# A hybrid attention and MLP layer: where the banded units of the last attention stage stand, and where the last group's second norm is done

### Which function is being tuned?

```python
# x (8, 2048, 1024); one layer, then a final RMSNorm
h = rmsnorm(x, norm_mix_g) * (1.0 + sc1) + sh1
proj = jnp.einsum('bsd,de->bse', h, w_in)                # (B, S, 1440)
y_mla = mla_group(...)   # 8 heads, dense causal, softmax over up to 2048 keys
y_swa = swa_group(...)   # 8 query heads on 2 KV heads, banded: own block of 128 and the one before
x = x + g1 * jnp.einsum('bse,ed->bsd', jnp.concatenate([y_mla, y_swa], -1), w_o)
h = rmsnorm(x, norm_mlp_g) * (1.0 + sc2) + sh2           # the second norm
u = jnp.square(jax.nn.relu(jnp.einsum('bsd,df->bsf', h, w_up)))    # 1024 -> 4096
x = x + g2 * jnp.einsum('bsf,fd->bsd', u, w_down)
return rmsnorm(x, final_g)
```

### What does the change do?

In the last attention stage the banded blocks 0, 1, 2 and 3 stood behind dense heads 4, 6, 8 and 8; now blocks 0 and 1 stand behind head 4, block 2 behind head 6 and block 3 behind head 8. The first stage keeps its order. Apart from this, the second norm of the last group, which was issued in one piece after the first up projection, is issued in five parts ahead of the blocks 3 to 7 of that projection: the sum and the reciprocal root first, then two of its eight column blocks each.

```diff
-                ns = [hp] if 0 < G < NG - 1 else [[], [0], [1], [2, 3]][hp]
+                ns = [hp] if 0 < G < NG - 1 else ([[], [0], [1], [2, 3]] if G == 0 else [[], [0, 1], [2], [3]])[hp]
...
-        def mlp_up(q, G):
+        def mlp_up(q, G, between=()):
             s_, us = q % 2, (q * 4 + G) % 2
             for fc in range(8):
+                if 3 <= fc < 3 + len(between):
+                    between[fc - 3]()
                 b = rotU.next()
...
-        mlp_up(0, 0)
-        for f in c_norm(NG - 1):
-            f()
+        mlp_up(0, 0, c_norm(NG - 1))
```

### What does the profiler show before the change?

The page is one execution under the profiler, slowest core; times in us unless marked ns, Lnnn a source line. Parts: engine busy times, 40 slices in busy tenths (PEclk is TensorE's granted clock), DMA queues, the critical chain, the costliest instruction groups (busy, mean ns, idle before and its releaser), DMA issues.

```text
span 934.1 us, 13035 instructions; the slowest of 8 cores (930.2 to 934.1 us)
## 1 busy us (share of the span) xinstructions
PE 824.3 (88%) x4263; PEld 374.8 (40%) x4263; DVE 415.1 (44%) x673; ACT 507.2 (54%) x750; POOL 171.7 (18%) x182
## 2 busy tenths in 40 slices
PE   2767758887989899998998999999999999999994
PEld 1324323433444344433443444444444444444441
DVE  2263878767566742557733112222111222111566
ACT  3055465777887788885785443223443223445543
POOL 6050212222111110346640000000000000002441
PEclk9769989999999999998999999999999999999997
DMA  9992322433320070209646005230224000000224
GB/s 192 167 167 89 102 46 55 92 85 52 58 46 1 1 168 19 85 12 238 113 75 106 0 1 91 36 55 1 40 51 78 13 1 1 1 1 1 91 91 181
DMA packets 13585, 63.11 MB, mean 68 GB/s; under 512 B 1728, under 2 KB 1984, under 8 KB 9808
## 3 DMA queue, kind: packets, MB, share of 16 engines
q0 software_dynamic: 8192, 36.02, 23.2%
q1 hardware_dynamic: 5328, 26.27, 8.3%
HBM read 89.90 MB, written 8.39 MB: 105 GB/s over the span
## 4 chain that ended last, share of the span: by engine, by line
PE 74%; DVE 8%; ACT 7%; issue 5%; DMA 4%; POOL 1%; DVEq 0%; ACTq 0%; POOLq 0%
PE ps L508 65%; PE ps L1030 5%; PE ps L974 5%; DMA arena<-wada 4%; ACT arena L999 2%; DVE arena L1018 1%; DVE arena L1064 1%; ACT arena L1287 1%; DVE arena L1337 1%; DVE arena L1066 1%; DVE arena L745 1%; ACT arena L512 1%; ACT arena L554 1%; ACT arena L1165 1%; DVE arena L520 1%
## 5 line engine op out<-in xcount | busy, mean ns | idle before, releaser
L508 PE MATMUL ps<-arena 128*128 128x512 bf16 (+3 forms) x3623 | 740.1, 350 | 88.1 <-DMA arena<-wada 23.0
L508 PEld LDWEIGHTS ps<-arena 128*128 128x128 bf16 x3623 | 318.8, 99 | 470.7 <-issue 142.5
L1319 DVE SCALAR_TENSOR_TENSOR arena<-ps,arena 128x512 f32<-128x512 f32 x128 | 95.8, 750 | 312.8 <-PE ps L508 312.8
L1306 ACT ACTIVATE arena<-ps 128x512 f32<-128x512 f32 x128 | 76.3, 596 | 209.9 <-PE ps L508 209.4
L999 ACT ACTIVATE arena<-ps 128x1024 bf16<-128x1024 f32 x158 | 158.4, 1021 | 48.9 <-PE ps L974 25.4
L659 POOL TENSOR_TENSOR arena<-arena 128x512 f32<-128x512 f32 (+2 forms) x49 | 64.1, 1309 | 187.7 <-ACT arena L1165 186.5
L1030 PE MATMUL ps<-arena 128*128 128x512 bf16 (+1 forms) x320 | 86.4, 352 | 5.1 <-DVE arena L1018 4.2
L974 PE MATMUL ps<-arena 128*128 128x512 bf16 (+1 forms) x320 | 85.5, 349 | 5.2 <-ACT arena L999 4.9
L1307 ACT ACTIVATE arena<-arena 128x512 bf16<-128x512 f32 x128 | 80.8, 631 | 12.2 <-ACT arena L1306 0.6
L1022 POOL TENSOR_TENSOR arena<-arena 128x512 bf16<-128x512 f32 x32 | 42.0, 1311 | 199.5 <-ACT arena L1021 133.1
L1165 ACT ACTIVATE arena<-arena 128x512 bf16<-128x512 f32 x56 | 35.4, 632 | 42.7 <-DVE arena L1319 35.6
(11 more groups left out here) (62 smaller groups left out, 362.8 us busy)
## 6 DMA issues: line engine op xcount, KB each, us to landing
arena<-wada POOLq DMA_DIRECT2D x24, 512.0 KB, 7.0
arena<-xt SPq DMA_DIRECT2D x8, 1024.0 KB, 9.2
arena<-xt SPq DMA_DIRECT2D x4, 2048.0 KB, 13.3
arena<-wup POOLq DMA_DIRECT2D x8, 1024.0 KB, 13.4
arena<-wdn POOLq DMA_DIRECT2D x8, 1024.0 KB, 19.2
out<-arena SPq DMA_DIRECT2D x12, 512.0 KB, 3.1
arena<-win POOLq DMA_DIRECT2D x11, 256.0 KB, 39.6
arena<-wo POOLq DMA_DIRECT2D x1, 2048.0 KB, 21.0
```

What stands on the lines that cost most here:

```text
L508: S.op("pe", lambda h: h.matmul(bk(bank, rows, cols), lhsT=lhsT, rhs=rhs, start=start, stop=stop), r=r, w=[bankb[bank]])
L1306: S.op("act", lambda h, b=b, rs=rs: h.activation(out=TMP[rs], in_=bk(b), func=AF.Relu), r=[bankb[b]], w=[bTMP[rs]])
L1319: S.op("dve", lambda h, b=b, fb=fb: h.scalar_tensor_tensor(out=X1T[G][:, fb, :], in0=bk(b), scalar=MODCOL[:, 40 + fb:41 + fb], in1=X1T[G][ ...
```

### How fast was the old version?

| what | value |
|---|---|
| time, median of 3 runs (lowest to highest) | 937.09 us (936.09 to 938.27) |
| time of the profiled execution, its slowest core's span | 936.0 us, 934.1 us |
| busy, share of the span: PE, ScalarE, VectorE, GpSimd | 88%, 54%, 44%, 18% |
| up projection's Relu (L1306), mean of one | 596 ns |
| up projection's Square (L1307), mean of one | 631 ns |
| banded units: read of the sum by VectorE (L1064, L1066), one at 424.01 and 424.73 us | 0.69 us each |
| MLP, 520 to 540 us: PE busy, matmuls begun | 20.00 of 20.00 us, 95 |
| last attention stage, 380 to 410 us: busy of 30 us, PE, ScalarE | 28.85, 25.82 us |

### Faster or slower?

Run time stayed within half a per cent, down by 0.29%.

The changed kernel took 933.75 us (median of 6 runs, 932.61 to 935.14) where the kernel before took 936.65 us in 6 runs. The ratio is 0.9971 with a 95% interval of 0.9961 to 0.9981: 2.9 us faster, with 1.8 to 3.7 us as bounds. The profiled execution took 933.7 us.

The account below looks back on a forecast made before the run. PE was taken to bound the kernel, except in gaps where it waits for short chains on other engines. Terms -2.5 - 0.5 + 1.2 - 1.6 = -3.4 us, shrunk a little, gave 934.0 us, range 931.0 to 937.2.

Parts of the forecast that it names:

- Waits at the end: End of attention: with two banded units last instead of four, PE's waits of 5.2 us fall by about 2.5 us.
- Banded units further ahead: Middle of the last attention stage: a run of four banded units behind head 4 was charged 1.2 us.
- The clock: End of attention: the granted clock comes back sooner only in part, since two waits remain; 0.5 us won.
- The norm: Up projections: norm dealt over the first one uses ScalarE's spare time; about 1 us of stall remains, 1.6 us won.
- The strongest way to slower: Run of four stalls PE 4 us with its own low clock, end keeps its waits and clock: 939.5 us; slower 0.11.

### Why was the prediction right, and where it was not?

The forecast was 934.0 us, 3.1 us less than before; measured were 933.75 us, 2.9 us less. The direction and the main place, the end of attention, were right. One of its four terms, the norm's 1.6 us, was not there at all. The terms that came true add to about 2 us, so the total came out so near in part by luck.

**The main cause.** Four banded units stood last in the attention stage. When the queue of units drained, PE waited 1.23, 2.08 and 1.88 us for VectorE and ScalarE, and this idle time brought a low TensorE clock to the output projection behind it. The change leaves two banded units there, with waits of 1.49 and 1.68 us; from the first banded block to the end of the last wait the kernel takes 48.10 us where it took 49.64 us. With the order of the blocks changed alone, the kernel took 0.9978 of the time before (2.1 us less), with the norm dealt alone 0.9996; with no banded block last at all it took 0.9949 (4.8 us less), with waits of 1.29 us and a clock of 1.00.

**Waits at the end: forecast -2.5 us, found -2.4 us. Right.** In the rows of the slowest cores they fell from 5.19 to 3.17 us, by 2.0 us. The third wait of before is 0.4 us too short in this sum, since the product ahead of it ran at half clock (1.01 us where it takes 0.59 us): on a core where it did not, the wait was 2.29 us in place of 1.88 us and nothing ended later. The first wait, of a banded product that waits for the read that frees its output bank, is gone, because one banded unit less drains. The second fell from 2.08 to 1.49 us, because the two last masks took 2.12 us where they took 3.22 us: the first of them took 0.68 us in place of 1.77 us, the second 1.53 and 1.52 us. Before, GpSimd multiplied the last dense heads' result at 420.73 us, just ahead of the masks, and now at 424.27 us, behind them. The Trainium skill, GPSIMD Engine Reference, section Specifications, says that GpSimd shares its interfaces to SBUF with VectorE, and that instructions of VectorE with two SBUF inputs contend for them. The mask is such an instruction, and the trace agrees as far as it goes: masks that begin while GpSimd works are stretched (420.76 and 422.46 us before, 421.77 us now), the one that began at 421.17 us, ahead of GpSimd's instruction of 421.40 us, is not, and neither are reads of PSUM beside a busy GpSimd (423.33 us, 0.69 us). No run tried this by itself.

**Banded units further ahead: forecast +1.2 us for a run of four, found +1.3 us, but not for the run.** The waits amid the last stage were 0.24, 0.20, 0.23 and 0.44 us and are now 1.14, 0.20, 0.58 and 0.45 us, 1.26 us more. With the same blocks hung one behind each of four heads the wait of 1.14 us was gone, but others came, and the stretch from the first block to the end of attention was only 0.20 us shorter (47.90 and 48.10 us). Most of the cost belongs to any banded block amid the dense heads. Together these two terms were forecast at -1.3 us, and the stretch that holds both became 1.54 us shorter. That the rows add to only -1.1 us is a matter of reading: a row counts a wait from the end that a matmul shows, 0.38 us after its start, though the next could begin after 0.22 us, and the shortest gaps it leaves out.

**The clock: forecast -0.5 us, found -0.3 us in these two traces and -0.9 us over six kernels. The right mechanism, and the right size within what the runs can tell.** The argument was that two waits remain, so the clock comes back sooner only in part. From the end of the last wait to the first read of the output projection, 10 matmuls, it takes 2.87 us at full clock; in the mean of 8 cores it took 4.61 us before and 4.32 us after. Two more kernels with four banded units last took 4.67 and 4.83 us, two more with two banded units last 3.78 and 3.44 us, so the averages are 4.70 and 3.85 us. The low clock came on all 24 cores of the former three, and on 7, 5 and 3 of 8 cores of the latter three, though their waits are the same to 0.01 us; what decides between the cores stays open. What was too high is the reading of the clock before, 3.4 us from a mean of 0.66 over 10 us: most of that stretch's low clock fell on idle time, and the 10 matmuls lost 1.7 us (4.58 beside 2.87 us). That the idle time causes it, a run shows that put 18 unread matmuls into the waits of the kernel before: the chain on VectorE was the same, those 10 matmuls took 2.96 us on all cores, and the kernel was 2.2 us faster (0.9976). The Trainium skill, TensorE: Matmul & The Clock Gate, section "What's actually happening", has the clock set by how busy the array has just been, between half rate and 2.4 GHz; by that rule the dummies hold it up, and the trace agrees, 1.00 on 8 cores from 416 to 442 us instead of 0.83 to 0.87.

**The norm: forecast -1.6 us, found nothing. This step failed.** The argument was that Relu and Square leave ScalarE time in the first up projection, and that the temporaries would leave about 1 us of a stall of 2.54 us. They left all of it: 0.69 + 1.86 = 2.55 us. Relu and Square take the three temporaries in turn, and so does the norm, by a counter of its own; interleaved, VectorE often waits until ScalarE has squared the block just before, ScalarE then waits for VectorE (0.95, 0.34 and 0.95 us), and the slack that the dealing was to use is idle again. With the norm dealt alone the kernel took 0.9996 of the time before; with the same dealing, but one temporary for Relu and two for the norm, it took 0.9977, and both stalls were gone. The forecast named the temporaries and priced them as a few waits of VectorE's length; it did not add up what they take from an engine that is nearly full.

**Two terms that were missing, at the norm.** The matmul that adds up the squares was issued behind three blocks of the up projection, and PE stood 0.81 us for it. The row names the Square as what ended the wait; the last add on GpSimd, which that matmul needs, ran from 474.05 to 475.20 us, and PE went on at 475.45 us. That it is this add is read from the trace and was not tried by itself. Against this stands a clock: the stall in one piece brought a low clock on some cores (0.91 from 480 to 500 us on 4 of 8 before), the stall in two pieces on none. What that costs is seen in the kernel with no banded block last, where the output projection runs at full clock on all cores: from its first read to the third up projection it takes 86.95 us on the cores that kept their clock at the stall and 88.6 us on the three that did not. The changed kernel takes 88.0 us on four of its cores: 1.1 us over the former, 0.6 us under the latter. In the mean of the cores the two cancel, 88.12 us beside 87.99 us with the order changed alone.

**The sum** for the slowest cores, core 1 before and core 5 after, from the first banded block to the third up projection: -1.56 (the waits at the end and those further ahead) - 0.11 (the clock of those 10 matmuls, 4.58 and 4.47 us) + 1.09 (the norm, 88.04 beside 86.95 us) - 1.14 us, and the timelines give 142.32 - 140.60 = 1.72 us less. The last term, 88.09 beside 86.95 us, is a granted clock of 0.81 from 439 to 444 us, which only the four cores of one die of the kernel before show; the same order of blocks ran without it on the four others and on all cores of two more kernels, so it is not shown to be the change's doing. Behind the third up projection the two executions differ by another 0.65 us, which no part of the change touches and which varies as much among the cores of one kernel. The mean of all cores, first block to end, is 2.35 us less, the measured times 2.9 us with 1.8 to 3.7 us as bounds. The strongest way to slower, a run of four that stalls PE for 4 us with a low clock of its own, did not happen: its longest wait was 1.14 us, at a clock of 1.00.

### What carries over to other kernels?

Where a software pipeline drains, look at which kind of unit stands last, and put the kind with the longest chain on the other engines further ahead, where independent work follows it; the low clock that follows a series of waits adds to their cost (1.7 us behind waits of 5.2 us here), and is best priced between two fixed points of the program, not by a mean clock, and on all cores rather than on one. When work is dealt into another loop to use an engine's slack, look first for buffers that both take in turn, since an in-order engine turns such a wait into lost slack: here splitting three temporaries into one and two, with no memory added, made the difference between nothing and 2.2 us.

### What was not expected of the hardware?

- Matmuls that nobody reads made the kernel faster: 18 more of them in waits that ended no later (49.64 us from the first banded block to the last wait, as before), 0.9976 of the time.
- The low clock needs no long gap. Waits of 1.49 and 1.68 us, with two matmuls between them, brought it on 7 of 8 cores of the changed kernel, on 5 of 8 with the order changed alone and on 3 of 8 with one block a head; waits of 0.91 and 0.38 us brought it on none.
- The same stall of 2.53 us brought a low clock on some cores and not on others (0.91 and 1.00 from 480 to 500 us), at a cost of about 1.6 us (88.6 and 86.95 us with no banded block last); in two pieces, 0.69 and 1.86 us, it brought none on any core of the two kernels that have it so. What decides between the cores stays open.
